# Unread products in TensorE's first waits of a hybrid decoder step

## The chip, the cores and the metric

The kernel runs on one core of one Trainium2 chip. The metric is the device time in microseconds (us) of one execution; less is better. Engines are called as the profile calls them: PE is TensorE's matrix multiply (PEld its loading of weights), DVE is VectorE, ACT is ScalarE, POOL is GpSimd, SP is the sync engine, which only starts transfers. A q behind an engine's name means its instruction queue.

## What is computed

One layer of a decoder trunk, for 512 prompt tokens and 8 x 8 sample tokens with shared weights. What matters here is the layer's beginning:

```python
mod = jnp.einsum('bd,de->be', jax.nn.silu(c), w_ada) + b_ada
sh1, sc1, g1, sh2, sc2, g2 = [m[:, None, :] for m in jnp.split(mod, 6, axis=-1)]
h = x * (1 + sc1) + sh1
z = jnp.einsum('btd,de->bte', h, w_in) + b_in
a_glu, q, k, v, qi, ki, wi, uv, gate_logits = jnp.split(z, SPLIT_OFFSETS, axis=-1)
```

Then come three branches (a depthwise convolution, sparse attention, spatial gating), their gated sum, an output product with a layer norm, and a mixture of 16 experts with another. All of it is in 32-bit floats. `c` has 9 rows (one for the prompt, 8 for the samples); `x` has 576 rows of 1024.

## The kernel before, in words

The kernel is one program with a block for each engine, tied by semaphores. The order of PE's work is a list of steps written out by hand, `make_plan()`, which `full_plan()` extends; the block of PE (from line 2116 on) walks this list and issues each step's waits and products in that order. The other engines walk the same list and do their part of each step.

The list begins so: `cT` transposes the 9 conditioning rows; `xT` transposes the four tiles of the prompt (two steps each) and `xTs` the samples' rows; `par` transposes the small parameters (biases and norms), which 14 small transfers on ACT's queue bring; `adp` 0 forms the first quarter of the conditioning (32 products with a 128x32 stationary tile, line 2242; a product of 32-bit floats is two matrix instructions in the profile, so these are 64); `mT` 0 transposes the result back (line 2125), after ACT has copied it (line 1177); `mod` 0 is work of DVE (lines 1734 and 1444 to 1449) and ACT (line 1188), which scales and shifts two of the eight feature tiles of x. `acc` are the *carried projections*: six output tiles of the first projection (`EARLY`) are held open in PSUM, in banks 0 to 2 and 5 to 7, and each feature tile of h adds its product to them as soon as it is modulated (function `carry`, line 2135). `("acc", 0, 0, 6)` is the first of these, six products of 128x288, or 12 matrix instructions. Then `adp`, `mT`, `mod` and `acc` repeat for three more groups:

```python
for g in range(3):
    plan += [("acc", 2 * g, 0, 6), ("adp", g + 1), ("acc", 2 * g + 1, 0, 3), ("mT", g + 1), ("mod", g + 1), ("acc", 2 * g + 1, 3, 6)]
```

The weights come on SP's queue, in the order of its block: for each group g two halves of the conditioning's weights (line 771, 1024 KB each) and two pieces of the first projection's (line 778), and none of these waits for anything. Only later loads wait until PE gives room in a ring of slots.

PSUM has 8 banks: three (0 to 2) in turn for products, two (3, 4) for transposes, three (5 to 7) for the rest. The first tile of the first ring, bank 0, belongs to the first carried output and is first written in `("acc", 0, 0, 6)`.

The kernel has products that nobody reads already: `unread(times, cols)` (line 2162; the products are line 2166) issues some of 128x256 ahead of three steps of the list late in it, named in `fillers` (line 2168), and ahead of the experts (lines 2557 and 2559). They multiply an identity by constants.

Of the kernel before, what the change touches and what calls it, by code (L numbers as in the profile page):

```python
# [374 lines left out]
def build_in(nc, ctx, I, O, con_d, oh_d, row_d, tab_d, mod_d, h2_d, y_d, y2_d):  # L375
# [4 lines left out]
    def V(at, *dims):  # L380
        n = int(np.prod(dims))
        v = arena[:, at:at + n]
        if len(dims) == 2:
            v = v.rearrange("p (a b) -> p a b", b=dims[1])
        elif len(dims) == 3:
            v = v.rearrange("p (a b c) -> p a b c", b=dims[1], c=dims[2])
        elif len(dims) == 4:
            v = v.rearrange("p (a b c d) -> p a b c d", b=dims[1], c=dims[2], d=dims[3])
        return v

    con = V(A_CON, K_N)
    ident = con[:, K_ID:K_ID + P]
# [87 lines left out]
    banks = [psum[:, b, :] for b in range(8)]  # L480
# [282 lines left out]
    def _(sp):  # L763
# [24 lines left out]
        def load_rows():  # L788
# [15 lines left out]
            sp.dma_start(BC["lb"], I["ln1_b"].partition_broadcast(P)).then_inc(ev("rows_in"), 16)  # L804

        for _, what, n in sp_order:
            if what == "ring":
                if n < 2:
# [114 lines left out]
    def _(pool):  # L923
# [18 lines left out]
        for key in plan:  # L942
            kind = key[0]
            if kind == "ada":
# [16 lines left out]
                if n + 2 < 12:  # L961
                    load_bada(n + 2)
            elif kind == "nat":
                _, what, t = key
                if what == "w" and t == 0:
                    pool.wait_ge(ev("biasb"), 80)
# [154 lines left out]
    def _(act):  # L1121
# [27 lines left out]
        for key in plan:  # L1149
# [32 lines left out]
            elif kind == "mod":  # L1182
# [14 lines left out]
                act.dma_start(OH[0:NBUCK, :], oh_d).then_inc(ev("table_parts"), 16)  # L1197
            elif kind == "fm" and key[1] != "a":
                _, name, j, h = key
                cols = slice(h * HALF, h * HALF + HALF)  # L1200
                rg = early_in(key)
# [915 lines left out]
    def _(pe):  # L2117
# [19 lines left out]
        def mix_out(key, ks):  # L2137
# [21 lines left out]
                        last = pe.matmul(ps[NS * z:NS * z + NS, 0:256], MG[:, k, SEQ:NTOK], w[k][:, 256 * z:256 * z + 256], start=k == 0, stop=k == KT - 1)  # L2159
            return last  # L2160

        def unread(times, cols):

            pe.wait_ge(*mm.taken(("wo", 3, 1)))
            for _ in range(times):
                pe.matmul(mm.tile(("wo", 3, 1))[:, 0:cols], ident, con[:, 0:cols], start=True, stop=True)  # L2166
# [4 lines left out]
        for key in plan:  # L2171
            kind = key[0]
            if kind == "tk":
                continue
            if key in fillers:
                unread(*fillers[key])
            if kind == "mod":
                continue
            if kind == "acc":
                _, f, i0, i1 = key  # L2180
# [65 lines left out]
            elif kind == "xT":  # L2246
                _, t, z = key
# [7 lines left out]
            elif kind == "fm":  # L2255
                _, name, j, h = key
# [29 lines left out]
            elif kind == "nat":  # L2286
                _, what, t = key
# [33 lines left out]
            elif kind == "dots":  # L2321
                _, i, h = key
# [27 lines left out]
            elif kind == "lg":  # L2350
                _, i, c = key
# [25 lines left out]
            elif kind == "pt":  # L2377
                _, i, c = key
# [35 lines left out]
            elif kind == "gate":  # L2414
                _, x, f, h = key
# [5 lines left out]
            elif kind in ("seven", "five"):  # L2421
                _, x, m, k = key
# [11 lines left out]
            elif kind == "proj":  # L2434
                _, x, f, h = key
# [14 lines left out]
            elif kind == "h2T":  # L2450
                _, t, h = key
# [91 lines left out]
        def down(b):  # L2543
# [11 lines left out]
            last.then_inc(ev("dn_full"), 1)  # L2555

        unread(9, 256)
        gathered(0, 0, 16)
        unread(2, 256)
        for b in range(NBLK + 2):  # L2560
            if b < NBLK:
# [19 lines left out]
        for t in range(NT):  # L2581
# [5 lines left out]
            for k in range(KEPT):  # L2587
                if t == 0:
                    pe.wait_ge(ev("yo_up"), SENT + k + 1)
                for c in range(4):  # L2590
                    rows = slice(BLK * c, BLK * c + BLK)
                    last = pe.matmul(sum_banks(t)[0:n, c, :], OHT[k][rows, t, 0:n], YR[rows, YRS + k, :],
                                     start=k == 0, stop=k == KEPT - 1 and t < 2)
# [109 lines left out]
```

## Time and profile before

| | us |
|---|---|
| median of three runs | 1051.91 |
| the three runs | 1051.64, 1051.91, 1053.65 |
| span of the profiled execution, first to last instruction | 1043.5 |
| PE busy in it | 996.9 |
| mean granted PE clock, share of full speed | 0.974 |

The profiled execution's whole time isn't listed beside its span; the median lies 8.4 us above that span. Times in the profile count from the span's start. The granted clock is a share of 2.4 GHz: 1.00 is that level, 0.50 is 1.2 GHz, and a value between means that a stretch holds both. The chain that ended last is followed back from the last instruction, at each step to what released it.

### The profile page before, as it was taken

The numbers are of one execution on the slowest core, as the hardware profiler recorded it, in microseconds if no ns is written. First come the engines' busy times: TensorE is split into PE (matmuls) and PEld (weight loads), VectorE is DVE, ScalarE is ACT, GpSimd is POOL, SyncE is SP. The second block draws the span as 40 slices with busy tenths as digits, with TensorE's granted clock in tenths as the row PEclk, the third lists the DMA queues.
The fourth block names the chain that finished last, engine by engine and source line by source line (L and its number), as shares of the span: only waits on it lengthen the run. The fifth ranks groups of instructions, "written<-read, shape, count | busy, mean of one in ns | idle before, by whom it ended". The sixth has DMA issues, their size and how long they took to land.

```text
span 1043.5 us, 23467 instructions
## 1 busy us (share of the span) xinstructions
PE 996.9 (96%) x9507; PEld 694.7 (67%) x9507; DVE 547.8 (52%) x1381; ACT 198.9 (19%) x474; POOL 255.0 (24%) x284
## 2 busy tenths in 40 slices
PE   4999999999999999899999999999999998999995
PEld 4677777657776767567777764567666665766664
DVE  1131899985447888977436734677323221111138
ACT  1110012213222324132211110021111111111104
POOL 0010001824222223122435640000222122421123
PEclk8899999999999999999999999987999999999998
DMA  9973841654714406014054319244699999999986
GB/s 303 313 148 93 265 163 56 231 188 145 249 24 127 119 16 204 29 42 132 12 151 112 122 32 390 91 152 154 233 387 408 346 416 393 415 399 405 405 255 117
DMA packets 94004, 214.98 MB, mean 206 GB/s; under 512 B 23573, under 2 KB 48408, under 8 KB 89798
## 3 DMA queue, kind: packets, MB, share of 16 engines
q1 hardware_dynamic: 78388, 186.20, 50.0%
q0 software_dynamic: 6672, 19.67, 6.3%
q10 hardware_dynamic: 8841, 7.64, 2.7%
q8 instruction: 77, 1.26, 0.5%
q14 instruction: 26, 0.21, 0.1%
HBM read 201.12 MB, written 16.92 MB: 209 GB/s over the span
## 4 chain that ended last, share of the span: by engine, by line
PE 86%; DVE 6%; DMA 3%; issue 2%; ACT 1%; SPq 0%; POOL 0%; POOLq 0%; DVEq 0%; ACTq 0%
PE banks L2121 38%; PE banks L2531 15%; PE banks L2553 7%; PE banks L2135 6%; PE banks L2155 5%; PE banks L2125 3%; DMA arena<-in_w_ada 2%; PE banks L2234 1%; PE banks L2513 1%; PE banks L2166 1%; DMA arena<-expert_rows 1%; PE banks L2362 1%; PE banks L2540 1%; PE banks L2403 1%; PE banks L2242 1%
## 5 line engine op out<-in xcount | busy, mean ns | idle before, releaser
L2121 PE MATMUL banks<-arena 128*128 128x288 f32 (+6 forms) x1774 | 427.9, 396 | 4.3 <-PE banks L2234 1.7
L2121 PEld LDWEIGHTS banks<-arena 128*128 128x128 f32 (+1 forms) x1774 | 318.0, 191 | 107.1 <-issue 30.2
L2531 PE MATMUL banks<-arena 128*32 128x256 f32 x3136 | 180.5, 380 | 3.2 <-issue 3.2
L2531 PEld LDWEIGHTS banks<-arena 128*32 128x32 f32 x3136 | 108.0, 109 | 66.6 <-issue 5.1
L2049 DVE TENSOR_TENSOR arena<-arena,banks 128x128 f32<-128x128 f32 x49 | 14.1, 288 | 210.7 <-ACT arena L1354 210.4
L2553 PE MATMUL banks<-arena 128*32 128x256 f32 x1568 | 94.0, 378 | 0.0
L1052 POOL DMA_INDIRECT expert_rows<-arena,ints x44 | 42.9, 975 | 187.6 <-ACT arena L1365 183.8
L994 POOL TENSOR_SCALAR arena<-arena 128x288 f32<-128x288 f32 x46 | 45.9, 999 | 168.7 <-ACT arena L1276 102.1
L1431 DVE SCALAR_TENSOR_TENSOR arena<-arena 128x512 f32<-128x512 f32 x120 | 82.1, 746 | 0.0
L2135 PE MATMUL banks<-arena 128*128 128x288 f32 x256 | 69.2, 427 | 2.7 <-DVEq L1449 2.7
L2553 PEld LDWEIGHTS banks<-arena 128*32 128x32 f32 x1568 | 52.0, 109 | 23.8 <-issue 0.3
L2125 PE MATMUL banks<-arena 128*128 128x128 f32 (+7 forms) x295 | 46.6, 293 | 17.2 <-DMA arena<-constants 5.4
L2135 PEld LDWEIGHTS banks<-arena 128*128 128x128 f32 x256 | 50.0, 199 | 19.1 <-DVEq L1449 4.4
L2155 PE MATMUL banks<-arena 128*128 128x512 f32 x128 | 56.5, 594 | 1.1 <-DVE arena L1942 1.1
L2125 PEld LDWEIGHTS banks<-arena 128*128 128x128 f32 (+7 forms) x295 | 35.0, 153 | 31.3 <-issue 19.8
L1354 ACT ACTIVATE arena<-banks 128x128 f32<-128x128 f32 x49 | 13.6, 277 | 158.1 <-PE banks L2531 158.1
L958 POOL TENSOR_TENSOR arena<-arena 9x512 f32<-9x512 f32 x8 | 13.2, 1651 | 124.1 <-ACTq L1171 124.0
L2155 PEld LDWEIGHTS banks<-arena 128*128 128x128 f32 x128 | 23.7, 189 | 29.0 <-issue 29.0
L999 POOL TENSOR_TENSOR arena<-arena 128x288 f32<-128x288 f32 x30 | 28.6, 953 | 45.7 <-ACT arena L1283 38.3
L1490 DVE TENSOR_TENSOR arena<-arena 128x512 f32<-128x512 f32 (+3 forms) x48 | 36.4, 765 | 3.2 <-DVE arena L1534 0.7
L940 POOL TENSOR_TENSOR arena<-arena 128x1 f32<-128x1 f32 (+1 forms) x15 | 8.4, 561 | 114.5 <-DVE arena L1412 114.5
L1365 ACT ACTIVATE arena<-banks,arena 128x256 f32<-128x256 f32 x44 | 20.9, 474 | 75.2 <-PE banks L2553 75.2
(323 smaller groups left out, 1009.5 us busy)
## 6 DMA issues: line engine op xcount, KB each, us to landing
arena<-in_w_e_gate SPq DMA_DIRECT2D x16, 2048.0 KB, 10.9
arena<-in_w_e_up SPq DMA_DIRECT2D x16, 2048.0 KB, 13.0
arena<-in_w_e_down SPq DMA_DIRECT2D x16, 2048.0 KB, 17.7
arena<-in_w_ada SPq DMA_DIRECT2D x8, 2048.0 KB, 10.5
arena<-in_w_in SPq DMA_DIRECT2D x8, 2048.0 KB, 9.5
arena<-in_w_ada SPq DMA_DIRECT2D x8, 1024.0 KB, 11.5
arena<-in_x_prompt SPq DMA_DIRECT2D x8, 512.0 KB, 7.1
arena<-in_w_in SPq DMA_DIRECT2D x14, 256.0 KB, 7.8
```

What stands on the lines that cost most here:

```text
L994: own.link(pool.tensor_scalar(GT[:, z, :], GT[:, z, :], 1.0, None, ALU.add))
L999: own.link(pool.tensor_tensor(PJ[:, z, :], GT[:, z, :], PJ[:, z, :], ALU.mult))
L1052: pool.indirect_dma_start(quarters, bass.IndirectOffsetOnAxis(ints[:, I_DEST + d:I_DEST + d + 1], 0), YR[:, yr_of(d), :], None).then_inc(s ...
L1365: act.activation(YR[:, yr_of(d), :], banks[6 + d % 2][:, 0:256], ACT.Copy, scale=WBLK[:, d:d + 1]).then_inc(ev("yo_up"), 1)
L1431: stt(ACC[:, j, 0:SEQ], arena[:, bass.ds(w + (A_AE + j * EXT), SEQ)], arena[:, bass.ds(w + (A_CK + j * CW), 1)], ACC[:, j, 0:SEQ], ALU.mul ...
L1490: tt_(out, a, b, op).then_inc(ev("summed"), 1)
L2121: last = pe.matmul(out, a, b, start=k == 0, stop=k == len(pairs_) - 1)
L2125: return pe.transpose(out, src, ident[0:src.shape[0], 0:src.shape[0]])
L2135: return pe.matmul(early_in(key).tile(key)[:, 0:HALF], a_rows[:, k, a:a + P], HT[:, k, h * HALF:h * HALF + HALF], start=k == 0, stop=k == ...
L2155: last = pe.matmul(ps, MG[:, k, t * P:t * P + P], w[k], start=k == 0, stop=k == KT - 1)
L2531: last = pe.matmul(out, HG[:, g % 2, k, a:a + BLK], both_weights(i, k, c), start=k == 0, stop=k == KT - 1)
L2553: last = pe.matmul(banks[6 + b % 2][BLK * c:BLK * c + BLK, 0:256], HETB[:, b % 2, k, :], w[:, k, 256 * c:256 * c + 256], start=k == 0, sto ...
```

## The change

It adds a function that issues products of an identity (128x128) with 256 columns of the constants into bank 0, and issues some of them ahead of four steps of the list, before the waits of these steps: 4 ahead of `par`, 5 ahead of `adp` 0, 1 ahead of `mT` 0 and 4 ahead of `("acc", 0, 0, 6)`.

```diff
@@ -2159,6 +2159,13 @@
+        def keep_clock(times):
+
+            for _ in range(times):
+                pe.matmul(banks[0][:, 0:256], ident, con[:, 0:256], start=True, stop=True)
+
+        early_fillers = {("par",): 4, ("adp", 0): 5, ("mT", 0): 1, ("acc", 0, 0, 6): 4}
+
         def unread(times, cols):
@@ -2172,6 +2179,8 @@
             kind = key[0]
             if kind == "tk":
                 continue
+            if key in early_fillers:
+                keep_clock(early_fillers[key])
             if key in fillers:
                 unread(*fillers[key])
```

## Rows read from the trace of the kernel before

**Rows 1.** The page: busy time and share; granted clock in 40 slices; chain by engine.

```profile
PE 996.9 (96%) x9507; PEld 694.7 (67%) x9507; DVE 547.8 (52%) x1381; ACT 198.9 (19%) x474; POOL 255.0 (24%) x284
...
PEclk8899999999999999999999999987999999999998
...
PE 86%; DVE 6%; DMA 3%; issue 2%; ACT 1%; SPq 0%; POOL 0%; POOLq 0%; DVEq 0%; ACTq 0%
```

**Rows 2.** Timeline of PE: start, length, instruction; in brackets idle time before it, releaser.

```profile
18.09 0.35 PE L2125 MATMUL banks<-arena 72*128 72x72 f32 x1 [3.07 <-DMA arena<-in_conv_k]
21.79 3.64 PE L2242 MATMUL banks<-arena 128*32 128x128 f32 x64 [3.35 <-DMA arena<-in_w_ada]
25.91 0.45 PE L2125 MATMUL banks<-arena 128*128 128x128 f32 x1 [0.48 <-ACT arena L1177]
28.10 5.82 PE L2135 MATMUL banks<-arena 128*128 128x288 f32 x12 [1.74 <-DVEq L1449]
33.85 1.96 PE L2242 MATMUL banks<-arena 128*32 128x128 f32 x64
...
39.32 3.19 PE L2135 MATMUL banks<-arena 128*128 128x288 f32 x12 [0.28 <-DVEq L1449]
...
51.03 1.96 PE L2242 MATMUL banks<-arena 128*32 128x128 f32 x64
...
439.83 2.06 PE L2125 MATMUL banks<-arena 128*128 128x128 f32 x8 [4.17 <-DVE arena L1867]
```

**Rows 3.** Stretches: length, PE busy (count), granted clock, DMA share, GB/s.

```profile
15.02:16.40 1.38, 0.00 (x0) 1.00 1.09 329
16.40:18.09 1.69, 0.00 (x1) 0.50 1.12 330
...
33.40:33.92 0.52, 0.52 (x6) 0.92 0.95 316
88.20:91.40 3.20, 2.74 (x19) 1.00 0.04 6
91.40:91.60 0.20, 0.20 (x4) 0.77 0.00 0
...
94.80:95.00 0.20, 0.20 (x2) 0.70 0.00 0
...
439.60:439.80 0.20, 0.00 (x0) 0.67 0.00 0
...
443.00:443.20 0.20, 0.20 (x4) 0.80 0.00 0
...
622.09:623.22 1.13, 0.00 (x1) 1.00 0.00 0
...
719.50:720.00 0.50, 0.50 (x3) 0.94 0.00 0
```

**Rows 4.** The chain that ended last: start, length, what.

```profile
5.55 16.11 DMA arena<-in_w_ada
...
92.06 17.18 PE banks L2135 x64
...
700.30 2.75 PE banks L2166 x6
...
713.93 6.88 PE banks L2166 x18
...
721.70 0.87 PE banks L2166 x4
```

**Rows 5.** Line 771, second half of the second and of the fourth group.

```profile
L771 SPq DMA_DIRECT2D arena<-in_w_ada x1: 3260/3260/3260, 17.0 to 17.0; - x1
...
DMA to landing us min/median/max: 11.9/11.9/11.9
...
L771 SPq DMA_DIRECT2D arena<-in_w_ada x1: 2859/2859/2859, 31.7 to 31.7; - x1
...
DMA to landing us min/median/max: 11.3/11.3/11.3
```

## The prediction, made before the run

> **What bounds the kernel now.** I read the busy times and the chain of waits first. TensorE (PE) is busy 996.9 of 1043.5 us, and 86% of the chain that ended last is PE; the 40 slices of granted clock are 9 nearly everywhere, but 8 at the front [rows 1]. So a microsecond saved on PE's path at the front should reach the end, unless a transfer or another engine is late in its place.
>
> Then PE's timeline at the front, where the reader is to see four waits: 3.07 us ahead of the small parameters' transpose, 3.35 ahead of the first conditioning products, 0.48 ahead of their transpose, 1.74 ahead of the first carried projections [rows 2]. Last, the granted clock by stretches: PE has nothing to do from 15.02 us; the clock is 1.00 (2.4 GHz) until 16.40, then 0.50 (1.2 GHz), and stays so until inside the stretch from 33.40 to 33.92, through all the work between those waits [rows 3]. At 0.92 over 0.52 us the low part is 0.08, so the rise came at 33.48.
>
> Twins in the timeline give the cost [rows 2]: the 64 conditioning instructions took 3.64 us at the low clock and 1.96 at the full one (1.68 apart); the 12 carried ones 5.82 and 3.19 (2.63 apart). For the lone transpose I count nothing. Most there is to have: 1.68 + 2.63 = 4.3 us.
>
> **The change, part by part.** It removes and moves nothing and adds no wait and no DMA; SP's, ACT's and POOL's queues keep their order. It adds 14 products of 128x256 on PE, 4, 5, 1 and 4 ahead of the four waits. They write bank 0, whose first owner starts a new sum afterwards.
>
> Price of one: line 2166 is such a product already, and the trace shows two matrix instructions for each product of this kind (the first group there is `unread(3, 256)` and counts x6). Six took 2.75 us at the low clock, so a product is 0.92; four took 0.87 at the full one, so 0.43 [rows 4].
>
> - Ahead of the parameters, 4: 1.7 us at the full clock, 3.7 at the low, in a wait of 3.07. The cover is the parameters' transfer; what shows is nothing, or 0.6.
> - Ahead of the conditioning products, 5: 2.2 or 4.6 us, in a wait of 3.35. The cover is the weight load that lands at 5.55 + 16.11 = 21.66 [rows 4]; what shows is nothing, or 1.2.
> - Ahead of their transpose, 1: 0.43 or 0.92 us, in 0.48, covered by ScalarE's copy; nothing, or 0.4.
> - Ahead of the carried projections, 4: 1.7 or 3.7 us, in 1.74, covered by VectorE's modulation; nothing, or 1.9.
>
> So at the full clock the fillers fit the waits and cost nothing; at the low clock throughout they cost 0.6 + 1.2 + 0.4 + 1.9 = 4.1 us. Without any cover they would cost 14 x 0.43 = 6.0 us even at the full clock.
>
> **Which clock they meet.** When the first wait begins the clock is 1.00. At that clock the fillers leave two gaps: 15.02 + 1.74 = 16.76 to 18.09, 1.3 us, and 18.44 + 2.17 = 20.6 to 21.79, 1.2 us. The trace of before does not hold this case, so I bound it by rows [rows 2, 3]. A gap of 1.13 us at 622.09 left the clock at 1.00. It fell after 1.4 us without work here, and within 439.60 to 439.80 after some 4.0 us of it (PE's wait that ended at 439.83 was 4.17 long). But it also fell at 91.5 after a stretch in which PE was busy 2.74 of 3.20 us, with very small products among them (step `bd`, 8 columns each). So a gap of 1.2 or 1.3 can go either way.
>
> If the clock falls in a gap, it has to rise again. How long the low clock outlasted the start of unbroken products shows in four places [rows 2 to 4]: from 92.06 to 94.92 (2.9 us), from 439.83 to 443.08 (3.3), from 713.93 to 719.56 (5.6) and here from 28.10 to 33.48 (5.4). I take these as bounds of this case, not as a rule.
>
> - A fall in the first gap: work without breaks starts at 18.44. Rise after 2.9 us, at 21.3: 3.1 fillers by then, the other 1.9 take 0.8, so the conditioning products start 0.36 late and at the full clock: gain 4.3 - 0.36 = 3.9. Rise after 5.6, at 24.0: fillers until 23.0, the products a quarter done by 24.0 and ended at 25.4, as before; gain 2.6, from the projections.
> - A fall in the second gap: work starts at 21.79. Rise at 24.7: the last fifth of the products is faster, 25.1 instead of 25.4, gain 2.9. Rise at 27.4: the third filler is 0.4 late, the last four end at 28.8, the projections start 0.7 late at the full clock: gain 2.0.
>
> So with one fall the gain is 2.0 to 3.9 us against the profiled execution; the middle is 3.0. **Forecast:** one fall, the projections at the full clock. The profiled span goes from 1043.5 to 1040.5. That execution's whole time isn't listed; the median of the runs, 1051.91, lies 8.4 us over the span, and the change touches nothing outside it. Where the low clock ended earlier than in the profile before the change, there was less to win: by the bounds above the rise after 28.10 lies at 31.0 to 33.7, half of which low time is lost, 1.45 to 2.8 us. The three runs (1051.64, 1051.91, 1053.65) spread by 2.0. I keep the 3.0 for the median, **1048.9**, and put up to 1.2 us less into the range.
>
> **What is late next.** The second group's weights are issued at 17.0 and land 11.9 us later, at 28.9 [rows 5]. Their products began at 33.85; after a gain of 3.0 they begin at 30.9, with 2.0 us to spare; after 4.3 at 29.5, with 0.6. The fourth group's land at 31.7 + 11.3 = 43.0 and are wanted at 51.03 [rows 2, 5]. Later loads wait for room that PE gives and move with it. So I let the gain pass whole.
>
> **A rule against the trace.** Work alone did not keep the clock at 91.5, and 1.4 us without work was enough to lose it at 16.40 [rows 3]. The Trainium skill ("TensorE: Matmul & The Clock Gate", the part on the clock gate and its closing table) says that activity releases the throttle and idleness brings it back, so that gaps between bursts should be kept short. By this the fillers hold the clock from the first wait on, and the sum would be 4.3 us instead of 3.0. The row at 91.5 does not bear it out, so it is a rival with its own chance.
>
> **The rivals.**
>
> 1. *The clock never falls in these waits.* For: it is 1.00 when the first wait begins, both gaps are shorter than the idle times that lost it and hardly longer than the one that kept it [rows 3]. Against: the fall at 91.5, and that two gaps come close together. Gain 1.68 + 2.63 = 4.3: 1047.6. Chance 0.32.
>
> 2. *It does not do what it says:* the clock falls and the rise comes later than the bounds, at 28.5 or 30, since the work after 21.79 is fillers and small pieces joined by short breaks. By the last four fillers at the low clock, the projections start at 29.4 or 30.2 and end at 32.6 or 33.4 instead of 33.92: gain 1.3 or 0.5, 1051.0. For: before, 3.64 us of conditioning products did not bring it. Against: waits of 0.48 and 1.74 us followed there [rows 2], which are now filled. Chance 0.11.
>
> 3. *Slower: the fillers run at the low clock and are too long.* Place: PE's four waits. Price: the 4.1 us above, so that the 12 carried instructions start near 32.3; at the full clock they then end at 35.5, 1.6 later than before, at the low one at 38.1, 4.2 later: 1056. It decides at the rise: up to about 29.4 the change still gains, and behind about 33.4 it loses over 2.1. For: the clock need only be low when the first fillers start. Against: it is 1.00 at 15.02, and the fillers would then make PE work without a break from 15.02, 18 us ahead of that point, while the longest such delay in the rows is 5.6. Chance 0.05.
>
> **How the numbers follow.** About 0.2% (2.1 us) is what a measurement of this kernel can tell from no change. The forecast has 0.52; of its gains, 2.0 to 3.9 less up to 1.2, a good quarter lies below 2.1: 0.38 faster, 0.14 same. Rival 1 adds 0.32 to faster, rival 2 adds 0.11 to same, rival 3 is slower. Faster 0.70, same 0.25, slower 0.05. The range runs from rival 1's 1047.6, lowered by 0.5 for the spread of the runs, to 1051.5, which takes in the forecast's least gain (2.0 - 1.2 = 0.8) and half of rival 2. Left out are rival 3, half of rival 2 and some of the noise.
>
> **What would show it.** In the changed profile the 12 carried instructions should take near 3.2 us, not 5.82, with a granted clock of 1.00 on arrival, and the second conditioning group should start near 31 instead of 33.85. A first conditioning group of 1.96 us means rival 1; carried instructions over 5 us mean rival 2; fillers of 0.92 and a start of the projections behind 30 mean rival 3. I am wrong on the sum if the front is shorter but a later wait takes the gain, above all VectorE's near 440 us or the low clock at 700, or if the second group's products wait for their load.

## The result, and the profile after

| | runs | median us | ratio to before, 95% interval |
|---|---|---|---|
| before | 6 | 1052.78 (1051.46 to 1057.71) | |
| changed | 6 | 1046.41 (1043.45 to 1047.59) | 0.9942 [0.9918, 0.9965] |

The changed kernel is faster, by 3.7 to 8.6 us of 1053, and the median lies 0.7 us below the range given. Medians, ratios and counts of runs, here and below, leave out four executions of 1174.56 to 5857.01 us, one each of the kernels with the last two places, with the change run again, with the doubled fillers and with the fillers near 434 us. The profiled execution took 1047.34 us with a span of 1045.5, so 1.8 us lie around the span. By that the profiled execution of before, with a span of 1043.5, took about 1045.3 us, an estimate: it was over 6 us quicker than each of the six runs of before. The two spans can't be set against each other; their fronts can.

PE's timeline of the changed kernel, columns as in [rows 2]:

```profile
14.39 1.99 PE L2165 MATMUL banks<-arena 128*128 128x256 f32 x8
18.15 0.25 PE L2125 MATMUL banks<-arena 72*128 72x72 f32 x1 [1.76 <-DMA arena<-in_conv_k]
18.24 2.37 PE L2165 MATMUL banks<-arena 128*128 128x256 f32 x10
21.52 1.96 PE L2251 MATMUL banks<-arena 128*32 128x128 f32 x64 [0.91 <-DMA arena<-in_w_ada]
23.64 0.67 PE L2165 MATMUL banks<-arena 128*128 128x256 f32 x2 [0.16 <-PE banks L2251]
24.15 0.27 PE L2125 MATMUL banks<-arena 128*128 128x128 f32 x1
24.26 1.89 PE L2165 MATMUL banks<-arena 128*128 128x256 f32 x8
26.17 3.19 PE L2135 MATMUL banks<-arena 128*128 128x288 f32 x12
29.29 1.96 PE L2251 MATMUL banks<-arena 128*32 128x128 f32 x64
```

Line 2165 is the filler, line 2251 what was line 2242. The reader is to see that every piece that ran slowly in [rows 2] now has its short length: the conditioning instructions 1.96 us instead of 3.64, the transpose 0.27 instead of 0.45, the carried ones 3.19 instead of 5.82. The last two waits are closed, the first two shrunk to 1.76 and 0.91. The second conditioning group starts at 29.29 instead of 33.85. Of these 4.56 us, 0.27 are the first load's, which let the products start at 21.52 instead of 21.79. The other 4.29 are the front's own. The second group does not wait for its load.

The stretches of the same execution, columns as in [rows 3]:

```profile
16.38:18.15 1.77, 0.01 (x2) 1.00 1.11 331
...
20.60:21.52 0.92, 0.01 (x2) 1.00 1.09 346
21.52:29.29 7.77, 7.59 (x88) 1.00 1.09 345
...
83.70:87.20 3.50, 3.04 (x21) 1.00 0.03 6
429.80:433.70 3.90, 0.01 (x1) 1.00 0.00 0
433.70:437.20 3.50, 3.21 (x12) 0.51 0.49 150
```

The granted clock is 1.00 through both gaps. The first fall is the one behind VectorE's wait near 434 us. The small products behind which the clock fell at 91.5 in [rows 3] end at 87.2 here with it at 1.00; other profiles of the change differ there, as told below. So far the profile speaks for rival 1. What stays odd is the size, 6.4 us between the medians where the front shows 4.3.

### The profile page after: what moved, and what is told of

It reads as the page before. It is cut to its first block, busy times and chain, and to the rows that moved or that the text cites. A ratio compares the mean times of both kernels' runs of the same rounds, so it can differ in the third digit from the quotient of the medians.

```text
span 1045.5 us, 23523 instructions
## 1 busy us (share of the span) xinstructions
PE 1003.7 (96%) x9535; PEld 722.8 (69%) x9535; DVE 548.0 (52%) x1381; ACT 198.9 (19%) x474; POOL 254.4 (24%) x284
## 4 chain that ended last, share of the span: by engine, by line
PE 86%; DVE 6%; DMA 3%; issue 3%; ACT 1%; ACTq 0%; SPq 0%; POOL 0%; POOLq 0%; DVEq 0%
PE banks L2121 37%; PE banks L2540 15%; PE banks L2562 8%; PE banks L2135 6%; PE banks L2155 5%; PE banks L2125 3%; DMA arena<-in_w_ada 2%; PE banks L2243 1%; DMA arena<-expert_rows 1%; PE banks L2549 1%; PE banks L2522 1%; PE banks L2173 1%; PE banks L2371 1%; PE banks L2412 1%; DVE arena L1460 1%
## 5 line engine op out<-in xcount | busy, mean ns | idle before, releaser
L2540 PE MATMUL banks<-arena 128*32 128x256 f32 x3136 | 186.3, 380 | 1.8 <-issue 1.8
L2540 PEld LDWEIGHTS banks<-arena 128*32 128x32 f32 x3136 | 129.1, 109 | 47.3 <-issue 4.1
L2562 PE MATMUL banks<-arena 128*32 128x256 f32 x1568 | 101.8, 379 | 2.2 <-issue 1.9
L2562 PEld LDWEIGHTS banks<-arena 128*32 128x32 f32 x1568 | 61.4, 109 | 23.2 <-issue 6.7
L2135 PE MATMUL banks<-arena 128*128 128x288 f32 x256 | 65.1, 409 | 1.0 <-DVEq L1449 1.0
L2135 PEld LDWEIGHTS banks<-arena 128*128 128x128 f32 x256 | 47.3, 189 | 16.2 <-DVEq L1449 2.8
L2155 PEld LDWEIGHTS banks<-arena 128*128 128x128 f32 x128 | 23.7, 189 | 29.0 <-issue 29.0
```

Of the source, the lines that this page charges most:

```text
L2135: return pe.matmul(early_in(key).tile(key)[:, 0:HALF], a_rows[:, k, a:a + P], HT[:, k, h * HALF:h * HALF + HALF], start=k == 0, stop=k == ...
L2155: last = pe.matmul(ps, MG[:, k, t * P:t * P + P], w[k], start=k == 0, stop=k == KT - 1)
L2540: last = pe.matmul(out, HG[:, g % 2, k, a:a + BLK], both_weights(i, k, c), start=k == 0, stop=k == KT - 1)
L2562: last = pe.matmul(banks[6 + b % 2][BLK * c:BLK * c + BLK, 0:256], HETB[:, b % 2, k, :], w[:, k, 256 * c:256 * c + 256], start=k == 0, sto ...
```

## The experiments

Each was timed beside runs of the kernel before on the same chip, on three chips in all. Together, 93 such runs of before have a median of 1050.56 us (1049.72, 1051.01 and 1050.77 by chip), so the 1051.91 and 1052.78 of the small samples were high.

**The kernel before again.** No edit.

> The kernel before, unchanged, as a control. Theory 1 (the low clock at the front is the cost, its length differs between executions; the rest of the measured 6 us is difference between executions in later stages): ratio 1.000 with an interval that holds 1; the profile shows the clock at 0.50 for most of 22 to 31 us, the second conditioning group starts at 32 to 34 us. Theory 2 (the kernel before always loses more than the 4.3 us at the front, at places that the first profile happened not to show, such as waits in the expert stage): the span is near 1050 rather than 1043.5, and the stretch from the first to the last expert block is longer than the 282 us of the first profile.

1050.55 us (1044.37 to 1057.85), ratio 1.0013 [0.9989, 1.0036]. Its front in the timeline:

```profile
21.46 3.64 PE L2242 MATMUL banks<-arena 128*32 128x128 f32 x64 [3.01 <-DMA arena<-in_w_ada]
...
27.62 4.87 PE L2135 MATMUL banks<-arena 128*128 128x288 f32 x12 [1.74 <-DVEq L1449]
32.42 1.96 PE L2242 MATMUL banks<-arena 128*32 128x128 f32 x64
```

The line of its expert blocks in the view of the tile `banks` (shortest, median, longest in ns; first and last start), then the same line of the first profile of before:

```profile
L2531 PE MATMUL banks<-arena x3136: 377/377/404, 722.6 to 1014.1; 128*32 128x256 f32 x196
```

```profile
L2531 PE MATMUL banks<-arena x3136: 377/377/634, 722.9 to 1007.9; 128*32 128x256 f32 x196
```

Two things follow. The front of before varies: here the second group starts at 32.42, 1.4 us earlier than in the first profile. The clock was at 1.00 again from 25.2 to 28.4 us and then low once more up to 31.9. From the start of the first conditioning group to that of the second it is 10.96 us here, 12.06 in the first profile and 7.77 in the changed kernel's. And the expert blocks lasted from 722.6 to 1014.1, 291.5 us, where the first profile had 285.0 (the 282 of the expectation is not what this view gives). That profile was quick in a stage that the change does not touch, which is why its span was below the changed kernel's; the changed kernel's own blocks run from 717.0 to 1010.2, 293.2. In all twelve other profiles of this document they take 291 to 294 us. What made that one execution quick there stays open. Both theories held in part.

The spread of the runs goes with the clock. Among the control's runs the quickest, 1044.37, had a mean granted clock of 0.982, the slowest, 1057.85, one of 0.970. Over the 35 runs of before beside it, time and low-clock time (twice the missing share of the span) have a correlation of 0.94; on the other two chips it is 0.82 and 0.85.

**Narrow fillers.**

```diff
-                pe.matmul(banks[0][:, 0:256], ident, con[:, 0:256], start=True, stop=True)
+                pe.matmul(banks[0][:, 0:8], ident, con[:, 0:8], start=True, stop=True)
```

> The same 14 products at the same four places, but of 8 columns instead of 256. Theory 1 (it is the granted clock): the clock falls in the waits as before, second conditioning group at 32 to 34 us, ratio 0.998 to 1.002. Rival (it is enough that instructions stand there, for instance since weights are loaded early and the first product after a wait starts sooner): second group earlier than 31 us, ratio near 0.994.

1050.82 us, ratio 1.0005 [0.9983, 1.0027]. Its timeline, and its stretches:

```profile
21.52 3.33 PE L2251 MATMUL banks<-arena 128*32 128x128 f32 x64 [1.22 <-DMA arena<-in_w_ada]
...
27.38 4.87 PE L2135 MATMUL banks<-arena 128*128 128x288 f32 x12 [0.95 <-DVEq L1449]
32.18 1.96 PE L2251 MATMUL banks<-arena 128*32 128x128 f32 x64
```

```profile
17.50:21.50 4.00, 2.38 (x11) 0.51 1.09 343
...
24.40:27.80 3.40, 2.28 (x29) 1.00 1.10 342
27.80:31.30 3.50, 3.50 (x9) 0.51 1.08 347
```

The front is that of the control (32.42 there, 32.18 here). As many instructions at the same places, but of 8 columns, left the clock low in two stretches and won nothing. So it is not enough that instructions stand there: the gain comes with the clock. PE counted as busy 2.28 of 3.40 us in the last stretch before the clock fell at 27.8.

**Only the first two places.** Run twice.

```diff
-        early_fillers = {("par",): 4, ("adp", 0): 5, ("mT", 0): 1, ("acc", 0, 0, 6): 4}
+        early_fillers = {("par",): 4, ("adp", 0): 5}
```

> Only the 4 and 5 fillers ahead of the parameters and of the first conditioning products. Theory 1: these keep the clock up to the conditioning products (64 instructions in 1.96 us instead of 3.64); in the unfilled waits of 0.5 and 1.7 us behind them the clock may fall, so the 12 carried instructions take 3.19 to 5.82; second group at 29.4 to 32 us, ratio 0.995 to 0.998. Rival (only the fillers right ahead of the carried projections matter): second group after 32 us, ratio 0.999 to 1.001.

> Only the fillers ahead of the parameters and of the conditioning products, again. In its first profile the clock held through the two unfilled waits of 0.5 and 1.7 us behind them. Theory A (the last five fillers matter in the executions in which the clock falls in those waits): between the changed kernel and the kernel before, ratio 0.996 to 0.999. Rival (the last five do nothing): the ratio of the changed kernel.

First 1048.52 us, ratio 0.9996 [0.9972, 1.002], above the range expected, then on another chip 1045.3 us, 0.9969 [0.9947, 0.9992]. The two profiles differ; the timeline of the first run, that of the second, and a stretch of the second:

```profile
26.13 3.19 PE L2135 MATMUL banks<-arena 128*128 128x288 f32 x12 [1.74 <-DVEq L1449]
29.25 1.96 PE L2251 MATMUL banks<-arena 128*32 128x128 f32 x64
```

```profile
25.98 4.70 PE L2135 MATMUL banks<-arena 128*128 128x288 f32 x12 [1.74 <-DVEq L1449]
```

```profile
25.60:29.10 3.50, 3.12 (x7) 0.51 1.09 345
```

The conditioning products are at the full clock in both (1.96 us). In the first the clock survived the open waits of 0.48 and 1.74 us, in the second it fell at 25.6, in the same wait, and the carried ones took 4.70 us. So the last five fillers are worth 1.5 us in those executions in which the clock would fall. How often that is, two profiles don't say. The times of the second run can't be told from the changed kernel's beside it (1045.88), those of the first not even from before.

**Only the last two places.**

```diff
-        early_fillers = {("par",): 4, ("adp", 0): 5, ("mT", 0): 1, ("acc", 0, 0, 6): 4}
+        early_fillers = {("mT", 0): 1, ("acc", 0, 0, 6): 4}
```

> Only the 1 and 4 fillers ahead of the transpose and of the first carried projections. Theory 1: the clock falls in the first two waits as before, the conditioning products take 3.64 us, then work without break from 21.8 us brings the clock back at 24.7 to 27.4; fillers at the low clock delay up to 0.7 us; carried instructions in 3.2 us; second group at 31 to 32 us, ratio 0.997 to 0.998. Rival (only keeping the clock from the start helps): second group at 33 us or later, ratio 0.999 to 1.001.

1048.45 us, ratio 0.9995 [0.9974, 1.0016], where 0.997 to 0.998 was expected. The timeline:

```profile
21.12 3.64 PE L2251 MATMUL banks<-arena 128*32 128x128 f32 x64 [3.21 <-DMA arena<-in_w_ada]
...
27.57 3.19 PE L2135 MATMUL banks<-arena 128*128 128x288 f32 x12
30.70 1.96 PE L2251 MATMUL banks<-arena 128*32 128x128 f32 x64
```

The clock fell in the first waits; the stretch from 25.20 to 30.70 shows it back at 1.00, in time for the carried instructions. The second group starts at 30.70, 0.3 us earlier than the 31 to 32 expected, 1.4 later than with all four and 1.7 earlier than in the control. So the front wins about half of what separates the control from the changed kernel; the times don't show it.

**All but the first place.**

```diff
-        early_fillers = {("par",): 4, ("adp", 0): 5, ("mT", 0): 1, ("acc", 0, 0, 6): 4}
+        early_fillers = {("adp", 0): 5, ("mT", 0): 1, ("acc", 0, 0, 6): 4}
```

> The change without the 4 fillers ahead of the parameters: the first wait of 3 us stays empty. By the prediction's own case (a fall in the first gap): the clock falls there, the 5 fillers start at 18.4 us at the low clock, the rise comes at 21.3 to 24.0, the conditioning products start 0.4 to 1.2 us late, the second group at 29.7 to 31.2 us: ratio 0.996 to 0.998, up to 2 us above the changed kernel. Rival (the clock holds all the same, since the 5 fillers come soon enough): second group at 29.3 us, the changed kernel's time.

1048.15 us, ratio 0.9993 [0.997, 1.0015], where 0.996 to 0.998 was expected. Timeline and stretches:

```profile
18.34 0.35 PE L2125 MATMUL banks<-arena 72*128 72x72 f32 x1 [3.52 <-DMA arena<-in_conv_k]
18.49 3.79 PE L2165 MATMUL banks<-arena 128*128 128x256 f32 x10
22.21 1.96 PE L2251 MATMUL banks<-arena 128*32 128x128 f32 x64
...
29.99 1.96 PE L2251 MATMUL banks<-arena 128*32 128x128 f32 x64
```

```profile
14.80:17.90 3.10, 0.02 (x1) 1.00 1.10 332
17.90:21.40 3.50, 3.06 (x8) 0.51 1.10 341
21.40:30.00 8.60, 8.41 (x93) 1.00 1.10 345
```

This is the case that I forecast for the change, and its arithmetic holds at its early bound for the rise: the clock fell in the open wait, the five fillers ran partly at the low clock (3.79 us instead of 2.37), the rise came at 21.4, and the second group starts at 29.99, where 33.85 - 3.9 = 29.95 had been worked out. It only isn't the case of the changed kernel. The median lies 2.3 us above the changed kernel's beside it, more than this front explains; the intervals of the two ratios overlap.

**Twice as many fillers.**

```diff
-        early_fillers = {("par",): 4, ("adp", 0): 5, ("mT", 0): 1, ("acc", 0, 0, 6): 4}
+        early_fillers = {("par",): 8, ("adp", 0): 10, ("mT", 0): 2, ("acc", 0, 0, 6): 8}
```

> Twice as many fillers at each of the four places (8, 10, 2, 8), so PE has no gap there, but is late. At the full clock each place then lasts longer than its wait: about 1.5 us ahead of the conditioning products, 0.4 ahead of the transpose, 1.7 ahead of the carried ones, so the second group starts at 33.0 us instead of 29.3, all at the full clock. If the front's time passes whole to the end, the time lies 3.7 us above the changed kernel's, ratio to before 0.998 to 1.001. Rival (a later stage, above all the experts' transfers, takes back part of what the front wins, so that a late front costs little): less than 2 us above the changed kernel's.

1052.14 us, ratio 1.0008 [0.9986, 1.0031]; the changed kernel beside it had 1047.03. The timeline:

```profile
19.36 4.53 PE L2165 MATMUL banks<-arena 128*128 128x256 f32 x20
23.82 1.96 PE L2251 MATMUL banks<-arena 128*32 128x128 f32 x64
...
33.47 1.96 PE L2251 MATMUL banks<-arena 128*32 128x128 f32 x64
```

The second group starts 33.47 - 29.35 = 4.1 us later than in the changed kernel beside it, all at the full clock, and the mean time is 4.4 us higher (1052.1 against 1047.7, 11 runs each). As far as 11 runs each can tell, the front passes whole to the end, and no later stage takes it back. It is also the price of too many fillers: the whole win.

**The change twice more.** No edit.

> The changed kernel once more, beside the kernel before on one chip. Theory A (the change is worth the front's 4.3 us at most, its spread aside; the measured 6 us came from few runs that differ by up to 13 us in their later low-clock time): ratio 0.995 to 0.998, that is 2 to 5 us, the 12 carried instructions in 3.2 us, second conditioning group near 29.3 us. Theory B (the change also wins later, since the later stages always meet the clock better): ratio 0.992 to 0.995 again.

> The changed kernel a third time, on one chip with the three kernels below. Theory A: ratio to before 0.995 to 0.998, 12 carried instructions in 3.2 us, second group at 29.0 to 29.5 us; of the 17 us without use of the full clock at the front nothing is left. Theory B (the first 6 us were all the change's): 0.992 to 0.995.

0.9963 [0.9947, 0.998] and 0.9975 [0.9954, 0.9996], at 1047.03 and 1045.88 us. The second group starts at 29.35 and 29.58; from the timeline of the first of these profiles, then of the other:

```profile
26.23 3.19 PE L2135 MATMUL banks<-arena 128*128 128x288 f32 x12
29.35 1.96 PE L2251 MATMUL banks<-arena 128*32 128x128 f32 x64
```

```profile
21.81 1.96 PE L2251 MATMUL banks<-arena 128*32 128x128 f32 x64 [1.23 <-DMA arena<-in_w_ada]
...
29.58 1.96 PE L2251 MATMUL banks<-arena 128*32 128x128 f32 x64
```

Theory A holds: with the first six, 29 runs have a median of 1046.61 us, 4.0 below the 1050.56 of the 93 runs of before. The three ratios stand for 6.1, 3.9 and 2.6 us; the first was a small sample of a wide spread.

The granted clock of every run agrees with the profiles. Its mean is 0.978 over the 93 runs of before and 0.985 over the 29 of the change, which is 46 us of low clock in an execution against 32. It is 0.978 with narrow fillers, 0.979 with the last two places, 0.980 without the first, and 0.981 and 0.985 in the two runs with the first two. So without the first place the other runs kept less of the clock than the changed kernel's, though the front of its one profile comes close.

The fall behind the small products is not mended. In these two profiles the clock falls there as in before, at 87.4 and 87.9 us, after the same work: PE was busy 3.03 of the 3.50 us up to 87.40 in the first of them, and 3.04 of 3.50 in the first profile of the change, where the clock stayed at 1.00.

**Fillers in VectorE's wait near 434 us.** Run twice, on top of the change.

```diff
                         if tt.old(kk):
                             pe.wait_ge(*tt.room(kk))
+                        if kk == ("pt", 3, 0, 0):
+                            for _ in range(8):
+                                pe.matmul(tt.tile(kk)[:, 0:256], ident, con[:, 0:256], start=True, stop=True)
                         pe.wait_ge(ev("probs_ready"), 2 * u + n + 1)
```

> The change, and 8 such products more in the 4.2 us wait on VectorE that ends near 434 us in the changed kernel, written to the bank that the waiting transposes then overwrite (3.5 us at the full clock). Theory A (low clock behind a wait costs half of itself): the low stretch of 3.4 us from 433.7 is gone, the 8 transposes and 4 products behind the wait take 2.2 us instead of 3.7; 1.5 us less than the changed kernel if nothing takes it back. Rival (VectorE sets the pace there): the stretch is gone from the record, but PE waits as much longer at its next steps, and the time is that of the changed kernel within 0.5 us.

> The change with the 8 products more in the wait that ends near 434 us. Theory A (that wait costs 1 us where the low stretch behind it is 3.4 us long and some 6 us where it is 13.7 us long, as two profiles of the changed kernel show): 1 to 2 us less than the changed kernel on this chip, ratio to before 0.993 to 0.996. Rival (VectorE sets the pace there): the changed kernel's time within 0.5 us.

1046.3 us (five runs), ratio 0.9959 [0.9943, 0.9975] where the change had 0.9963, then 1045.75 us, 0.9966 [0.9943, 0.9989] where it had 0.9975. The place in the first profile of the changed kernel, then in the second run with the edit, and a stretch of that run:

```profile
425.66 4.15 PE L2121 MATMUL banks<-arena 128*128 128x288 f32 x16
434.00 2.06 PE L2125 MATMUL banks<-arena 128*128 128x128 f32 x8 [4.18 <-DVE arena L1867]
...
439.58 6.11 PE L2121 MATMUL banks<-arena 128*128 128x288 f32 x24
```

```profile
429.60 4.15 PE L2121 MATMUL banks<-arena 128*128 128x288 f32 x16
433.59 3.62 PE L2396 MATMUL banks<-arena 128*128 128x256 f32 x16
437.86 0.66 PE L2125 MATMUL banks<-arena 128*128 128x128 f32 x4 [0.65 <-DVE arena L1867]
438.92 0.63 PE L2125 MATMUL banks<-arena 128*128 128x128 f32 x4 [0.41 <-DVE arena L1867]
...
442.52 2.70 PE L2121 MATMUL banks<-arena 128*128 128x288 f32 x10
```

```profile
430.00:437.00 7.00, 7.00 (x32) 1.00 0.00 0
```

The fall is gone, and from one group of line 2121 to the next takes 442.52 - 429.60 = 12.9 us instead of 439.58 - 425.66 = 13.9. So 1.0 us is won on the spot, not 1.5: a second wait on VectorE of 0.41 us appears, now that PE is faster. In the times it can't be told from nothing; the medians lie 0.7 and 0.1 us below the changed kernel's. That it beats the changed kernel is not shown.

## Why the prediction was right and wrong

**What the low clock costs, right for the profile that it was read from.** The pieces shrank by the twins' differences, 1.68 and 2.63, and by 0.18 us for the transpose that I had left out: 4.49 us. The 0.2 that the 4.29 are short of it went to the third filler, below. The narrow fillers show that it is the clock. In the control the low clock cost less, 10.96 - 7.77 = 3.2 us, since the clock was back at 1.00 for a while and for good some 1.5 us earlier; the 1.2 us less in my range allowed for that.

**The price of a filler and the fit, right.** At the full clock a filler took 0.43 us again. The last wait is filled without delay; ahead of the transpose, 0.67 us pass instead of 0.48, so that filler costs the 0.2, where I had said nothing or 0.4. Of the gaps left, the first was longer than worked out (1.76 for 1.3), the second shorter (0.91 for 1.2).

**"One fall", wrong.** The step that failed is "So a gap of 1.2 or 1.3 can go either way", which the forecast settled for one fall. In all five profiles with the four places filled (the changed kernel three times, the edit near 434 us twice) the clock held from the first wait to the carried projections, across gaps of 0.8 to 1.9 us. Rival 1 was the case, at a chance of 0.32; its 4.3 us are near the 4.0 between the medians of 29 and 93 runs. My rows held one gap of 1.13 us that kept the clock and idle times of 1.4 and 4.0 that lost it, and I gave much weight to the fall at 91.5, among very small products. The narrow fillers had a fall of that kind too, with PE busy for most of the stretch before it; the fillers of 256 columns had none. Why the same open wait of 1.74 us kept the clock in one profile with the first two places and lost it in the other stays open. The length of a gap alone does not separate the cases: one of 1.92 us kept the clock in the second run with the edit near 434 us. The Trainium skill's rule ("TensorE: Matmul & The Clock Gate", the part on the clock gate), that activity holds the clock and idleness loses it, gave the right sum here. The fall at 27.8 us in the narrow run, behind a stretch with PE busy in 2.28 of 3.40 us, is a row that it would not have led me to expect.

**The base, wrong.** 1048.9 was 1051.91 - 3.0; many runs give 1050.56 - 4.0 = 1046.6. So about 1.0 of the miss is the gain and 1.3 the median of three runs from which I subtracted. Of the 6.4 us between the medians of the result, the 2.4 above 4.0 are such luck of small samples too. The step that the median "lies 8.4 us over the span, and the change touches nothing outside it" took the difference for work around the span. That is 1.8 us; the other 6.6 were the quickness of that one execution, mostly in the expert blocks. Nothing in the single profile said so, but three runs that all lay over 8 us above its span were a warning.

**The range, too narrow.** It took 0.5 us for the spread of the runs. Single runs of before span 1044 to 1058, so a median of six moves by more than that.

**What is late next, right.** No load is waited for at 29.29, and with the doubled fillers the shift of the front, 4.1 us, came back as 4.4 us between the means of the times. **Rival 3** had its place right: the doubled fillers at the full clock already cost the gain. **Rival 2** did not occur in the profiles of the change; what I had for it, that the conditioning products did not bring the clock back, did not hold in the control, where it rose behind them.

## What to carry to other kernels

Short waits at the start of a product engine's work can cost time behind them too: look for pieces that have a faster twin later in the same timeline, and price the low clock by the pair. Here fillers of 256 columns that fit the waits at the full clock held it, and fillers of 8 columns did not. Some of the four places won part of the front in the profiles, and twice as many fillers gave the gain back. Before subtracting from a median, set the profiled execution's span against the runs, and where they differ by more than the ends of a run explain, don't trust the totals of that one profile.

## What was not expected of the hardware

The same wait of 4.2 us near 435 us was followed by a low stretch of 3.4 us in one profile of the changed kernel and of 13.7 in another, where 24 instructions of line 2121 took 8.77 us instead of 6.11. The stretch, and the timeline, of the change's second profile:

```profile
435.60:449.30 13.70, 13.27 (x64) 0.50 0.26 78
```

```profile
443.81 8.77 PE L2121 MATMUL banks<-arena 128*128 128x288 f32 x24
```

Stretches like these go with the spread of one kernel on one chip, 1044 to 1058 us in the control's twelve runs. To see a change of 4 us took dozens of runs, or a look at the stretch itself.

Transposes brought the clock up by themselves, as their pace shows. In the run with narrow fillers, 12 transposes took 2.47 us (0.21 each) and the 8 behind them 1.09 (0.14 each), with nothing but transposes before. Eight of this kind took 2.06 us at the low clock behind the wait near 434 us, and 1.09 at 446.65 in the same profile with the clock at 1.00. From the run with narrow fillers:

```profile
8.87 2.47 PE L2125 MATMUL banks<-arena 128*128 128x128 f32 x12 [0.29 <-ACT arena L1181]
11.62 1.09 PE L2125 MATMUL banks<-arena 128*128 128x128 f32 x8 [0.28 <-DVE arena L1741]
```

The Trainium skill ("TensorE: Matmul & The Clock Gate", the part on PE-mode transpose) says that transposes do not count as activity in the same way, beside figures for bf16. These rows of 32-bit transposes differ, and the fillers' full clock at 14.4 us rests on it, since nothing but transposes ran before them. The stretches can't show the rise: they give 1.00 from the span's start on, also where eight transposes took 1.97 us.
